# A hybrid decoder layer on eight cores: attention scores of both key/value groups in one step, decay rows by f32 transpositions

**Trace summary.** The page is one execution under the profiler, slowest core; times in us unless marked ns, Lnnn a source line. Parts: engine busy times, 40 slices in busy tenths (PEclk is TensorE's granted clock), DMA queues, the critical chain, the costliest instruction groups (busy, mean ns, idle before and its releaser), DMA issues.

```text
span 1947.7 us, 45172 instructions; the slowest of 8 cores (1934.4 to 1947.7 us)
## 1 busy us (share of the span) xinstructions
PE 1838.6 (94%) x13005; PEld 1074.0 (55%) x13005; DVE 1287.6 (66%) x3265; ACT 1060.6 (54%) x2328; POOL 172.4 (9%) x270
## 2 busy tenths in 40 slices
PE   4999998998998999999999999999999999999998
PEld 3556554443345555655665655665655565565554
DVE  4442357887974778774677777687765777765444
ACT  4531146532245776665766757766646676664332
POOL 1001000000000000011110101000001000011110
PEclk9999999998998999999999999999999999999999
DMA  9865384446468552546642536542557354376554
GB/s 219 204 140 98 66 216 112 90 88 119 103 160 229 127 99 77 121 120 149 133 86 68 121 78 143 129 88 66 104 107 177 71 120 99 80 146 133 87 100 119
DMA packets 90643, 233.37 MB, mean 120 GB/s; under 512 B 8660, under 2 KB 30472, under 8 KB 89192
## 3 DMA queue, kind: packets, MB, share of 16 engines
q0 software_dynamic: 48048, 137.56, 40.3%
q1 hardware_dynamic: 42360, 92.93, 14.4%
HBM read 313.41 MB, written 45.65 MB: 184 GB/s over the span
## 4 chain that ended last, share of the span: by engine, by line
PE 72%; DVE 12%; ACT 6%; issue 6%; DMA 3%; DVEq 1%; ACTq 0%; SPq 0%
PE ps L1013 18%; PE ps L992 17%; PE ps L999 16%; PE ps L961 8%; PE ps L1195 3%; DVE sb_xr L1671 1%; PE ps L967 1%; DVE sb_sg L1616 1%; DVE sb_mix L1616 1%; DVE sb_scal L1616 1%; DMA sb_wout<-sC 1%; DVE ps L1616 1%; DVE sb_scal L1885 1%; DMA sb_wout<-cV 1%; DMA sb_xr<-xin 1%
## 5 line engine op out<-in xcount | busy, mean ns | idle before, releaser
L992 PE MATMUL ps<-sb_hT,sb_ring 128*128 128x320 bf16 (+5 forms) x2640 | 474.6, 323 | 17.6 <-DVE sb_sg L1616 8.7
L999 PE MATMUL ps<-sb_hT,sb_ring 128*128 128x320 bf16 (+5 forms) x2640 | 471.7, 322 | 8.5 <-DVE sb_sg L1616 4.2
L1013 PE MATMUL ps<-sb_ring,sb_actb 128*128 128x512 bf16 x1892 | 436.1, 381 | 9.8 <-DVE sb_actb L1616 6.0
L992 PEld LDWEIGHTS ps<-sb_hT,sb_ring 128*128 128x128 bf16 x2640 | 252.7, 99 | 174.7 <-issue 30.6
L999 PEld LDWEIGHTS ps<-sb_hT,sb_ring 128*128 128x128 bf16 x2640 | 252.8, 98 | 161.7 <-issue 15.9
L1351 ACT ACTIVATE sb_sg<-ps 128x320 f32<-128x320 f32 (+5 forms) x276 | 132.5, 480 | 329.4 <-PE ps L992 260.9
L1013 PEld LDWEIGHTS ps<-sb_ring,sb_actb 128*128 128x128 bf16 x1892 | 178.5, 98 | 214.0 <-issue 20.8
L1671 DVE SCALAR_TENSOR_TENSOR sb_xr<-ps,sb_xr 128x512 f32<-128x512 f32 x344 | 231.4, 687 | 90.6 <-PE ps L1013 87.9
L1616 DVE TENSOR_TENSOR sb_actb<-sb_sg,ps 128x320 bf16<-128x320 f32 (+4 forms) x330 | 177.2, 537 | 123.3 <-PE ps L999 87.0
L1616 DVE TENSOR_TENSOR sb_sg<-sb_sg,ps 128x320 f32<-128x320 f32 (+5 forms) x276 | 148.8, 539 | 139.9 <-ACT sb_sg L1355 135.2
L961 PE MATMUL ps<-sb_win,sb_mix 128*128 128x512 bf16 (+1 forms) x1024 | 221.2, 361 | 2.3 <-DVE sb_mix L1616 1.0
(11 more groups left out here) (283 smaller groups left out, 2065.9 us busy)
## 6 DMA issues: line engine op xcount, KB each, us to landing
sb_ring<-wgu POOLq DMA_DIRECT2D x110, 512.0 KB, 6.9
sb_ring<-wd POOLq DMA_DIRECT2D x55, 512.0 KB, 7.9
sb_ring<-wgux POOLq DMA_DIRECT2D x44, 512.0 KB, 6.2
y<-sb_xr SPq DMA_DIRECT2D x43, 512.0 KB, 4.2
sb_mix<-win SPq DMA_DIRECT2D x8, 1426.0 KB, 15.3
sb_xr<-xin SPq DMA_DIRECT2D x22, 512.0 KB, 16.0
sb_ring<-wdx POOLq DMA_DIRECT2D x22, 512.0 KB, 5.8
x<-sb_xm SPq DMA_DIRECT2D x14, 512.0 KB, 3.0
```

Source lines behind the costliest of these rows:

```text
L992: m = e.matmul(ps[:, 0:w], wgu(p, j)[:, 0, dc, :], hTv(p)[:, dc, t0:t0 + w], start=dc == 0, stop=dc == 7)
L999: m = e.matmul(ps[:, 0:w], wgu(p, j)[:, 1, dc, :], hTv(p)[:, dc, t0:t0 + w], start=dc == 0, stop=dc == 7)
L1013: m = e.matmul(ps[0:nt, :], actv[:, jl, i * 128:i * 128 + nt], wd(p, gi, jl)[:, half * 512:(half + 1) * 512], start=jl == 0, stop=jl == nj ...
```

**Old kernel.**

- time, median of 3 runs: 1945.48 us (1943.61 to 1947.32)
- span of the profiled execution: 1947.7 us (slowest core; 1934.4 to 1947.7 over the cores)
- TensorE busy: 1838.6 us, 94%
- VectorE busy: 1287.6 us, 66%
- ScalarE busy: 1060.6 us, 54%
- share of the chain that ended last: TensorE 72%, VectorE 12%, ScalarE 6%, issue 6%
- mean granted TensorE clock: 0.989 on the slowest core

**Task.**

```python
# mLSTM, in chunks of L = 128 rows, carried from chunk to chunk
bcum = jnp.cumsum(fj, axis=1)
log_intra = bcum[:, :, None, :] - bcum[:, None, :, :] + ij[:, None, :, :]
m_t = jnp.maximum(log_inter, jnp.max(log_intra, axis=2))
scores = jnp.einsum('bthd,bshd->btsh', qj, kj) * jnp.exp(log_intra - m_t[:, :, None, :])
# sliding window: 8 query heads, 2 key/value heads, keys of this block and of the one before
s = jnp.einsum('bnqkgd,bnskd->bnkgqs', qb, k_band).astype(jnp.float32) * (dh ** -0.5)
p = sink_softmax(jnp.where(mask, s, -jnp.inf), sink)
o = jnp.einsum('bnkgqs,bnskd->bnqkgd', p.astype(v.dtype), v_band)
x = x + jnp.concatenate([y_m, y_a], axis=-1) @ p['w_out']
```

**Change tried.** The scores are made in two steps a chunk instead of four. One step takes two heads of each key/value group, eight matmuls, in turn from the lower and the upper 64 partitions, and writes the groups into two PSUM banks, which the plan must find free together. The heads are then worked off in the order 0, 2, 1, 3. The decay rows are spread by four f32 transpositions of a column that is broadcast along its free dimension (128 partitions), in place of f32 matmuls that select a row; they now wait for VectorE's copy of the scalars. The gate projection has 128 columns. A product of ones with a small diagonal becomes a transposition, and the multiplication that made the diagonal on VectorE is gone. The sample steps `s_Q` and `s_K` contract over 128 partitions, of which 112 are set to zero once. The assumed durations of the plan change with these.

```diff
+HEADS = (0, 2, 1, 3)
...
+                pair = len(busy) - ffn < 3 and len(banks) > 1
                 for ready, key in able[e]:
-                    if ready > self.now or (e == 'PE' and not room[key[1][0] in self.FFN]):
+                    if ready > self.now or (e == 'PE' and not (pair if self.stages[key][5] else room[key[1][0] in self.FFN])):
                         continue
                     order = self.stages[key][2] if e == 'PE' else (self.stages[key][2][0] == 5, ready)
...
                     self.bank[key[1]] = banks[0]
                     held[banks[0]] = reader if isinstance(reader, tuple) else (reader, key[1])
+                    if second:
+
+                        self.bank[second[0]], held[banks[1]] = banks[1], second[1]
...
-            m('PE', 'D', 1.4, dve('gate', c), dve('scal', c), was(dve('S', c - 1)), was(dve('rms1', c - 1)), reader='ACT')
+            m('PE', 'D', 0.75, dve('scal', c), was(dve('S', c - 1)), was(dve('rms1', c - 1)), reader='ACT')
...
-        for hp in range(4):
+        for n, hp in enumerate(HEADS):
             s = lambda e, name, us, *first, **kw: put(e, (name, c, hp), us, *first, rank=r, **kw)
-            s('PE', 'sc', 0.55, act('qaT', c), act('kaT', c), act('kaT', c - 1), act('qa2', c), was(dve('pv', c - 1, hp)), pe('PT', c, hp - 1) if hp else was(pe('PT', c - 1, 3)), reader=act('P', c, hp))
-            s('DVE', 'sc', 2.1, pe('sc', c, hp), act('qa2', c))
-            s('ACT', 'P', 1.4, dve('sc', c, hp))
-            s('PE', 'PT', 0.4, act('P', c, hp), pe('pv', c, hp - 1) if hp else was(pe('pv', c - 1, 3)), reader='ACT')
+            past = lambda name: pe(name, c, HEADS[n - 1]) if n else was(pe(name, c - 1, HEADS[3]))
+            if hp < 2:
+                s('PE', 'sc', 0.4, act('qaT', c), act('kaT', c), act('kaT', c - 1), act('qa2', c), was(dve('pv', c - 1, hp)), was(dve('pv', c - 1, hp + 2)), past('PT'),
+                  reader=act('P', c, hp), second=(('sc', c, hp + 2), act('P', c, hp + 2)))
+            s('DVE', 'sc', 2.1, pe('sc', c, hp % 2), act('qa2', c))
+            s('ACT', 'P', 1.4, dve('sc', c, hp), past('PT'))
+            s('PE', 'PT', 0.4, act('P', c, hp), past('pv'), reader='ACT')
             s('ACT', 'PT', 0.6, pe('PT', c, hp))
             s('PE', 'pv', 0.3, act('PT', c, hp), dve('ka', c), dve('ka', c - 1), was(pe('wo', c - 1, 1)), reader='DVE')
             s('DVE', 'pv', 0.8, pe('pv', c, hp))
...
-    sel = lambda hd: identf[0:4, hd:hd + 1].to_broadcast([4, 128])
...
-    Qm = bufB[0:NS, 3072:3584].bitcast(BF16).rearrange("p (l f) -> p l f", f=512)
-    Km = bufB[0:NS, 3584:4096].bitcast(BF16).rearrange("p (l f) -> p l f", f=512)
+    QmA = bufB[:, 3072:3584].bitcast(BF16).rearrange("p (l f) -> p l f", f=512); Qm = QmA[0:NS, :, :]
+    KmA = bufB[:, 3584:4096].bitcast(BF16).rearrange("p (l f) -> p l f", f=512); Km = KmA[0:NS, :, :]
...
-                for hd in range(4):
-                    m = e.matmul(ps[:, hd:hd + 1], sel(hd), car[:, 0:1], start=True, stop=True)
-                m.then_inc(*pe.up('rebase'))
+                e.transpose(ps[:, 0:4], car[:, 0:1].to_broadcast([4, 128]), identf[0:4, 0:4]).then_inc(*pe.up('rebase'))
...
-                    m = e.matmul(ps[0:36, 0:128], winv[:, dc, C_F:C_F + 36], hTr[:, dc, :], start=dc == 0, stop=dc == 7)
+                    m = e.matmul(ps[:, 0:128], winv[:, dc, C_F:C_F + 128], hTr[:, dc, :], start=dc == 0, stop=dc == 7)
...
-                m = e.matmul(ps[:, 4:8], onesf[0:4, :], dg, start=True, stop=True)
+                m = e.transpose(ps[:, 4:8], gts[:, 3, 127:128].to_broadcast([4, 128]), identf[0:4, 0:4])
...
-                e.wait_ge(*dve.at('G', c))
+                e.wait_ge(*dve.at('cp', c))
                 for hd in range(4):
-                    e.matmul(ps[:, hd * 128:(hd + 1) * 128], sel(hd), gts[:, 3, :], start=hd == 0, stop=False)
+                    e.matmul(ps[:, hd * 128:(hd + 1) * 128], SC[c % 2][:, 8 + hd:9 + hd].to_broadcast([128, 128]), identf[:, :], is_transpose=True, start=hd == 0, stop=False)
                 m = e.matmul(ps[:, :], identb[:, :], maskb[:, :].unsqueeze(1).to_broadcast([128, 4, 128]), start=False, stop=True)
                 m.then_inc(*pe.up('D', c))
...
-                kv = hp // 2
-                pr = slice(kv * 64, (kv + 1) * 64)
-                take(b, act, 'P', c, hp)
+
+                c, q = it[1:]
+                b2 = BANK['sc', c, q + 2]
+                take(b, act, 'P', c, q)
+                take(b2, act, 'P', c, q + 2)
                 e.wait_ge(*act.at('qaT', c))
                 e.wait_ge(*act.at('kaT', c))
                 for g_ in range(2):
-                    lq = qaT[pr, 2 * (hp % 2) + g_, :]
-                    e.matmul(ps[:, g_ * 256:g_ * 256 + 128], lq, kaT3[(c - 1) % 3][pr, :], start=g_ == 0, stop=False)
-                    m = e.matmul(ps[:, g_ * 256 + 128:g_ * 256 + 256], lq, kaT3[c % 3][pr, :], start=False, stop=g_ == 1)
-                m.then_inc(*pe.up('sc', c, hp))
+                    for part in range(2):
+                        for kv, bank in ((0, b), (1, b2)):
+                            pr = slice(kv * 64, (kv + 1) * 64)
+                            m = e.matmul(psb[bank][:, g_ * 256 + part * 128:g_ * 256 + part * 128 + 128], qaT[pr, 2 * q + g_, :], kaT3[(c - 1 + part) % 3][pr, :],
+                                         start=g_ + part == 0, stop=g_ + part == 2)
+                m.then_inc(*pe.up('sc', c, q))
...
-                e.matmul(ps[:, :], onesb[0:NS, :], Qm[:, l_, :], start=True, stop=True).then_inc(*pe.up('s_Q', bt, l_))
+                e.matmul(ps[:, :], onesb[:, :], QmA[:, l_, :], start=True, stop=True).then_inc(*pe.up('s_Q', bt, l_))
...
-                e.matmul(ps[:, :], onesb[0:NS, :], Km[:, l_, :], start=True, stop=True).then_inc(*pe.up('s_K', bt, l_))
+                e.matmul(ps[:, :], onesb[:, :], KmA[:, l_, :], start=True, stop=True).then_inc(*pe.up('s_K', bt, l_))
...
-                e.tensor_tensor_scan(B_, onesf[0:4, :], e_, car[:, 0:1], ALU.mult, ALU.add).then_inc(*dve.up())
...
+                e.tensor_tensor_scan(B_, onef[0:4, :].to_broadcast([4, 128]), e_, car[:, 0:1], ALU.mult, ALU.add).then_inc(*dve.up())
...
-                e.tensor_scalar(dg, identf[0:4, 0:4], G_[:, 127:128], None, ALU.mult)
...
-                e.wait_ge(*pe.at('sc', c, hp))
+                e.wait_ge(*pe.at('sc', c, hp % 2))
...
+                e.memset(bufB[:, 3072:4096], 0.0).then_inc(*dve.up())
```

More of the change, by code:

```diff
@@ L202, in __init__, with put @@
         self.now = 0.0
-    def put(self, engine, name, us, *first, rank=0, reader=None, lands=0.0):
-        self.stages[engine, name] = (us, [f for f in first if f], (rank, len(self.stages)), reader, lands)
+    def put(self, engine, name, us, *first, rank=0, reader=None, lands=0.0, second=None):
+        self.stages[engine, name] = (us, [f for f in first if f], (rank, len(self.stages)), reader, lands, second)
     def run(self):
@@ L212, in run @@
         held = [None] * 8
-        for key, (us, first, rank, reader, lands) in self.stages.items():
+        for key, (us, first, rank, reader, lands, second) in self.stages.items():
             open_ = [f for f in first if f not in self.end]
@@ L240, in run @@
                 key = best[2]
-                us, first, rank, reader, lands = self.stages[key]
+                us, first, rank, reader, lands, second = self.stages[key]
                 able[e].remove(best[1:])
@@ L342, in mixer @@
         m('ACT', 'hT', 1.05, pe('hT', c), *[has(pe(n, c - 1)) for n in ('gate', 'k', 'v')], *[was(pe(n, c - 1)) for n in ('o', 'q', 'ka', 'qa')])
-        m('PE', 'gate', 0.55, act('hT', c), has(pe('scal', c - 1)), was(pe('D', c - 1)), reader='DVE')
+        m('PE', 'gate', 0.55, act('hT', c), has(pe('scal', c - 1)), reader='DVE')
         m('ACT', 'gate', 0.65, pe('gate', c), has(dve('gate', c - 1)), c == FULL and dve('rebase'))
-        m('DVE', 'gate', 2.6, act('gate', c), c == FULL and ('SP', ('bi',)))
+        m('DVE', 'gate', 2.4, act('gate', c), c == FULL and ('SP', ('bi',)))
         m('PE', 'k', 1.75, act('hT', c), has(pe('upd', c - 1)), was(pe('sm', c - 1)), was(pe('kT', c - 1)), reader='ACT')
@@ L349, in mixer @@
         m('DVE', 'v', 0.7, pe('v', c))
-        m('PE', 'scal', 0.5 if full else 0.3, dve('gate', c), reader='DVE')
+        m('PE', 'scal', 0.4 if full else 0.25, dve('gate', c), reader='DVE')
         m('DVE', 'scal', 1.0, pe('scal', c), c > FULL + 1 and dve('sm', c - 2), c > 1 and dve('upd', c - 2), c > FULL + 1 and dve('qC', c - 2), c == FULL and dve('rebase'))
@@ L358, in mixer @@
             m('DVE', 'ka', 0.9, act('ka', c))
-            m('PE', 'kaT', 0.2, dve('ka', c), *[c > FULL + 1 and pe('sc', c - 2, hp) for hp in range(4)], reader='ACT')
+            m('PE', 'kaT', 0.2, dve('ka', c), *[c > FULL + 1 and pe('sc', c - 2, q) for q in range(2)], reader='ACT')
             m('ACT', 'kaT', 0.35, pe('kaT', c))
@@ L371, in mixer @@
```

(35 more changed lines are left out.)

**After the run.** Slower: a run takes 0.73% more time than it did.

The changed kernel takes 1959.64 us (median, 1957.95 to 1962.87), against 1944.56 us for the kernel before, run beside it: a ratio of 1.0073, 95% interval 1.0057 to 1.0089. It is slower by about 14 us. Some executions take some per cent longer, at a lower granted clock on one die or on both, whatever the kernel; they are left out of all ratios.

What follows compares the result with a forecast made beforehand. TensorE was taken to bound the kernel; decay rows 11.5, scores 9, gates about 0 and the diagonal product 3 us sum to 23.5 us, about 20 reaching the end: 1925 us predicted, between 1911 and 1940 us.

Steps and rivals of the forecast that it cites:

- TensorE bounds the kernel: Whole kernel: TensorE is busy for 1838.6 of 1947.7 us, so 109 us of its span is idle.
- about 23.5 us of its time goes: TensorE over the whole kernel: the sum of all forecast savings in its time, 23.5 us.
- Decay rows: TensorE, each chunk: eight f32 records become four, 1.15 to about 0.6 us, saving 0.55 us in 21 chunks, 11.5 us.
- the product of ones with a diagonal: TensorE, 64 records costing 11.5 us: a transposition of one record instead saves about 3 us.
- The scores: TensorE, 84 steps become 42: saves 13.9 us if row tiles run side by side, 4.6 if not; 9 taken.
- widening the gates from 36 to 128 columns: TensorE's gate projection, eight matmuls taking 0.62 us: the wider form gives about 0.
- about 20 of the 23.5 us reach the end: Whole kernel: about 20 us of the saved TensorE time shortens the run, since part becomes waits.
- the feed-forward fills the room: TensorE between mixer steps: feed-forward matmuls fill in, so time given up there should mostly come off the end.
- what changes on VectorE is off the path: VectorE: the work removed with the ones-times-diagonal product does not count towards the end time.
- the 14.5 us forecast for everything but the scores: TensorE: decay rows 11.5 us, gates about 0, ones-times-diagonal product about 3 us.
- the strongest way to be slower: Score steps: two-bank condition and new order make scores late, 0.8 us idle in each of 42; about 1956 us.
- Being slower: Whole kernel: a time above that of the kernel before, chance 0.06, against 0.87 for faster.

**Why the prediction was wrong.**

The main cause: the change makes the attention scores of both key/value groups at once, and the plan then lines up their two VectorE steps of 2.3 us back to back, 41 times. The steps that VectorE owes TensorE, most of all those of the feed-forward, wait behind them, TensorE runs dry, and the idle time exceeds what the cheaper matmuls saved. On one core the idle time that ended with a feed-forward step of VectorE grew from 17.8 to 37.8 us in the 1100 us of full chunks. With the pairs kept and the second VectorE score step put behind the first one's exponentials, no step was bunched and the kernel took 0.9898 of the time before instead of 1.0073; with the order dealt anew the same edit gave 0.9924 instead of 1.0095.

Step by step:

- Forecast: TensorE bounds the kernel, and about 23.5 us of its time goes. Right in sign and too small. Core 1's busy time fell by 31.8 us, from 1831.7 to 1799.9 us. Decay rows went from 1.15 to 0.60 us a chunk by their own lengths, as forecast, but the step behind them came 0.65 us earlier (1.09 to 0.44 us), which makes 13.6 us in 21 chunks instead of 11.5. Turning the product of ones with a diagonal into a transposition took its records from 11.5 to 6.2 us, where 3 us had been forecast. The scores were put at 9 us, between 4.6 and 13.9. Eight score matmuls took 0.33 us, as four had, so the two halves of the array do run side by side and 13.9 us go; with the pairs alone and VectorE's steps spaced, core 1 was busy for 14.3 us less than before. The Trainium skill says in "TensorE: Matmul & The Clock Gate", section "Part 3: Packing small matmuls — row/col tiling", that matmuls in different row groups run concurrently; this trace agrees, 0.33 us for eight as for four.
- Forecast: widening the gates from 36 to 128 columns gives about 0. Slightly off. The gate step's own matmuls stay at 0.6 us, but the step behind them starts 0.45 us after their start instead of 0.55 us (1053.54 to 1053.99 us after the change, 1002.45 to 1003.00 us before), about 3 us over 32 chunks. The same page, section "Weight-path perf modes — Fast Weight Load (FWL) and DoubleRow", says that the fast weight load is on for 128 weights that are not FP32. The trace shows no faster load inside the step: its matmuls start 0.056 us apart with 36 columns as with 128. The 0.1 us lie in the change to the next step, and whether the fast load brings them no run here shows, as none widened the gates alone.
- Forecast: about 20 of the 23.5 us reach the end, because the feed-forward fills the room, and what changes on VectorE is off the path. This step failed. The kernel before had 43.5 us of idle TensorE on core 1 between 700 and 1800 us, the changed one 75.5 us. The feed-forward can fill room only if VectorE has done its steps. The forecast gave the order of VectorE's work no price. Its total hardly moved (1287.6 to 1285.3 us busy); its order did. Even without the pairs the step was too hopeful. With the new instructions alone in the old order the kernel took 1931.8 us, 0.9916 of before, about 16 us less, while core 1 was busy for 25.3 us less. Its idle time grew by 12 us. That these 16 us are near the 14.5 us forecast for everything but the scores is luck: more was saved than forecast, and less of it reached the end.
- Forecast: the strongest way to be slower is that the two-bank condition (a pair needs two free PSUM banks at once) and the new order make the scores late, 0.8 us in each of 42 steps, for a time of about 1956 us. Right that the pair step could turn the sum, and 1956 us is near the 1960 us measured, but that is luck, as the mechanism was another: the scores come early on VectorE and other work comes late. With VectorE's two steps spaced the second bank is held a little longer still (12.3 instead of 11.7 us from the matmuls to the end of the second exponentials), and the kernel is faster by 1.7%. Being slower had been given a chance of 0.06.
- Not foreseen: more idle time went with a lower clock. The mean granted clock over the cores fell from 0.990 to 0.984. A core spent 41.1 us at the lower level before and 64.5 us after, in 8 and 14 stretches on average. One of them began during a gap of 2.89 us: from 1062 to 1068 us the granted clock was 0.50. 0.006 of 1950 us is about 12 us of TensorE time at full clock; an estimate, and it lies mostly inside the busy time, which fell nevertheless. With the pairs spaced the mean was 0.987, with four score steps 0.990.

What was shown and what was not: that unspaced pairs cost time is measured in three settings: 1.5% on the kernel before, 1.5% with all other new instructions, and 0.9% with those in a second order. That spacing VectorE's steps gives this back is measured in the same three, by 1.7% twice and, with the pairs alone, by 2% with a wide interval. That the order of work alone (the deal that the plan makes from its assumed durations) moves the kernel by up to 0.8% is measured too, for four score steps and, less surely, for the kernel before. So part of the 14 us may be luck in either direction. The spacing condition also re-deals the order of all other work; the rank holds over two deals, not over many. Not all of the idle time is the feed-forward's: of the 32 us by which it grew on core 1, 12 ended with other steps, mostly the mixer's own on VectorE and ScalarE. Whether the two-bank condition costs a little as well was not separated; it could lie in the difference in idle time between the spaced pairs and four steps, 59.5 against 47.0 us.

**What to carry to other kernels.**

Where a second engine serves both a priority job and the filler work, merging two small steps of the priority job on the first engine also merges their bursts on the second. Price the burst, not the sum. Here 84 bursts of 2.3 us on VectorE left TensorE idle for 43.5 us of 1100, and with 41 bursts of 4.7 us in their place it was 75.5 us. Ask also whether the early second result is used early; here it was not, as the second exponentials ended 11.7 us after the matmuls with bunching and 12.3 us without. Where a greedy plan orders everything, change the instructions in the old order first, and re-deal every variant at least once before believing a difference below 1%.

**What the runs showed of the hardware.**

- Eight 64-row bf16 matmuls of 128 columns, alternating between the lower and upper 64 partitions and writing to two banks, take 0.33 us to the next step's start, the same as four matmuls in one half.
- Four f32 transpositions of a column broadcast over 128 columns take 0.60 us, 0.44 us to the next step's start; eight f32 records of matmuls with 4 rows took 1.15 us, 1.09 us to the next step's start.
- During a TensorE gap of 2.89 us the granted clock fell to 0.50, and from 1062 to 1068 us it stayed there, 6 us of which half is lost. By this estimate the gap cost about twice its own length.
